# Halo columns in the FFN matmul, odd residual adds on GpSimd, and the final norm inside the FFN loop

**Profile.** How to read it: one execution, slowest core, us unless ns; L and a number is a source line. 1 busy time by engine, 2 the same in 40 slices (tenths; PEclk the granted TensorE clock), 3 DMA queues, 4 the chain that set the end, 5 groups by cost and what they waited for, 6 DMA issues and landing times.

```text
span 1652.2 us, 26110 instructions; the slowest of 8 cores (1636.5 to 1652.2 us)
## 1 busy us (share of the span) xinstructions
PE 1255.6 (76%) x7304; PEld 709.7 (43%) x7304; DVE 1008.2 (61%) x2098; ACT 789.7 (48%) x1726; POOL 202.5 (12%) x298
## 2 busy tenths in 40 slices
PE   0498798948487858488678787679899888888882
PEld 0153354527364646244334443334455444444440
DVE  1154454457475757455433335688888888888886
ACT  1222222135465656531333224776677666666663
POOL 1000000015162625200400000000100200000000
PEclk9999999977686858589899998899999999998995
DMA  9512111040300000690950000001151331200005
GB/s 170 128 42 92 51 42 42 26 80 2 66 2 15 2 1 2 103 257 1 135 56 1 1 1 1 1 1 14 17 67 14 38 47 14 26 1 1 1 1 203
DMA packets 82172, 72.99 MB, mean 44 GB/s; under 512 B 46832, under 2 KB 73584, under 8 KB 82032
## 3 DMA queue, kind: packets, MB, share of 16 engines
q0 software_dynamic: 61088, 36.48, 17.3%
q1 hardware_dynamic: 20944, 34.86, 6.8%
HBM read 99.41 MB, written 8.39 MB: 65 GB/s over the span
## 4 chain that ended last, share of the span: by engine, by line
PE 60%; ACT 14%; DVE 10%; DMA 7%; issue 6%; POOL 2%; DVEq 0%; ACTq 0%; POOLq 0%; SPq 0%
PE psall L235 59%; ACT arena L246 14%; DVE arena L257 6%; DMA arena<-xT 4%; DVE arena L249 4%; DMA arena<-tbh 2%; PE psall L238 2%; POOL arena L249 2%; DVE arena L262 1%; DVEq L107 0%; ACTq L107 0%; POOLq L107 0%; POOL arena L268 0%; SPq L268 0%; DVE arena L265 0%
## 5 line engine op out<-in xcount | busy, mean ns | idle before, releaser
L235 PE MATMUL psall<-arena 128*128 128x410 bf16 (+6 forms) x7016 | 1247.8, 338 | 345.8 <-ACT arena L246 211.6
L235 PEld LDWEIGHTS psall<-arena 128*128 128x128 bf16 x7016 | 690.5, 106 | 882.9 <-issue 483.6
L257 DVE SCALAR_TENSOR_TENSOR arena<-arena 128x410 f32<-128x410 f32 (+6 forms) x720 | 466.1, 649 | 251.0 <-ACT arena L246 195.9
L246 ACT ACTIVATE arena<-psall 128x410 f32<-128x410 f32 (+6 forms) x948 | 350.3, 408 | 532.7 <-PE psall L235 451.2
L246 ACT ACTIVATE arena<-arena 128x410 f32<-128x410 f32 (+7 forms) x692 | 404.6, 622 | 138.6 <-DMA arena<-xT 42.1
L249 DVE TENSOR_TENSOR arena<-psall,arena 128x256 f32<-128x256 f32 (+12 forms) x644 | 291.0, 473 | 138.6 <-PE psall L235 112.2
L249 DVE TENSOR_TENSOR arena<-arena 128x256 bf16<-128x256 bf16 (+5 forms) x362 | 154.2, 426 | 135.3 <-ACT arena L246 117.1
L249 POOL TENSOR_TENSOR arena<-arena 128x256 bf16<-128x256 bf16 (+3 forms) x212 | 138.7, 661 | 183.3 <-ACT arena L246 120.3
L268 POOL DMA_DIRECT2D arena<-w_up x44 | 40.2, 950 | 558.3 <-PE psall L235 558.0
L262 DVE CAST arena<-psall 128x416 bf16<-128x416 f32 (+3 forms) x72 | 43.2, 604 | 105.1 <-PE psall L235 97.0
L246 ACT ACTIVATE arena<-psall,arena 128x2 f32<-128x2 f32 (+3 forms) x79 | 33.1, 419 | 137.0 <-PE psall L235 132.8
(11 more groups left out here) (10 smaller groups left out, 5.6 us busy)
## 6 DMA issues: line engine op xcount, KB each, us to landing
arena<-xT SPq DMA_DIRECT2D x10, 1664.0 KB, 18.6
arena<-w_up POOLq DMA_DIRECT2D x44, 256.0 KB, 15.5
arena<-xT SPq DMA_DIRECT2D x4, 2016.0 KB, 10.3
yT<-arena SPq DMA_DIRECT2D x4, 1664.0 KB, 6.1
arena<-w_in POOLq DMA_DIRECT2D x6, 1024.0 KB, 35.3
arena<-w_down POOLq DMA_DIRECT2D x22, 256.0 KB, 16.4
arena<-tbh POOLq DMA_DIRECT2D x4, 576.0 KB, 12.6
arena<-w_xk POOLq DMA_DIRECT2D x1, 2048.0 KB, 19.4
```

The source lines that it names most:

```text
L235: return S.op("pe", lambda e: e.matmul(out, lhsT=lhsT, rhs=rhs, start=start, stop=stop), rd, wr)
L246: return S.op("act", lambda e: e.activation(out=out, in_=in_, func=func, **kw), rd, wr)
L257: return S.op("dve", lambda e: e.scalar_tensor_tensor(out=out, in0=in0, scalar=sc, in1=in1, op0=op0, op1=op1), rd, wr)
```

**Old kernel.**

| what | value |
|---|---|
| time, median of 2 runs (lowest to highest) | 1673.31 us (1657.46 to 1689.16) |
| the profiled execution: its time; the span of its slowest core | 1654.28 us; 1652.2 us |
| TensorE busy in the span | 1255.6 us (76%) |
| VectorE busy | 1008.2 us (61%) |
| ScalarE busy | 789.7 us (48%) |
| GpSimd busy | 202.5 us (12%) |
| from 1200 to 1300 us, inside the FFN: PE, DVE, ACT busy | 92.23, 86.26, 71.38 us |
| from 1400 to 1500 us: PE, DVE, ACT busy | 85.42, 84.89, 66.52 us |
| from 1600 to 1652 us, the end: PE, DVE, ACT busy | 19.02, 35.06, 19.16 us |

**Task.**

```python
def rms_norm(x, g):
    xf = x.astype(jnp.float32)
    y = xf * lax.rsqrt(jnp.mean(xf * xf, axis=-1, keepdims=True) + EPS)
    return (y * g.astype(jnp.float32)).astype(x.dtype)

def conv_ffn(h, w_up, w_ffn_conv, b_ffn_conv, w_down):
    up = causal_dwconv(h @ w_up, w_ffn_conv) + b_ffn_conv   # width 3: 2 earlier positions
    gate, val = jnp.split(up, 2, axis=-1)                   # 2816 channels each
    return (jax.nn.silu(gate) * val) @ w_down

...
        x = x + conv_ffn(rms_norm(x, g_ffn[l]), w_up[l], w_ffn_conv[l], b_ffn_conv[l], w_down[l])
    return rms_norm(x, g_final)
```

**Modification.** The up-projection computes each block with two extra columns to its left, so that nothing is carried over, and the first and the two other taps of the convolution read PSUM, without the copy to `U`. Of the eight residual adds of a step the four odd ones are copied out of PSUM by ScalarE and added by GpSimd. The final norm of block j follows the last down-projection of that block, inside the loop, with one output buffer in the place of two. `final_block` calls this helper, which is as before:

```diff
@@ -751,24 +751,22 @@
         hf_piece(0)
         hf_piece(1)
 
-        carry = A.alloc("carry", 44 * 2, F32)
-        carry3 = carry.v3(44)
-        MSET(carry.ap, 0.0, [carry])
-        carryb = []
-        for fc in range(44):
-            cb_ = Buf(f"carry{fc}", carry3[:, fc, :])
-            cb_.lastw = carry.lastw
-            carryb.append(cb_)
-        U = [A.alloc(f"U{i}", FBW + 2, F32) for i in range(4)]
+        TS(hf3[:, :, 0:2], hf3[:, :, 0:2], vcol(C_FLAG), ALU.mult, [hfp[0], vecs], [hfp[0]], s2=0.0, op1=ALU.add)
+        ost = A.alloc("ost", 8 * EBW, F32)
+        rsz = A.alloc("rsz", EBW, F32)
         tg = [A.alloc(f"tg{i}", FBW, F32) for i in range(2)]
         tv = [A.alloc(f"tv{i}", FBW, F32) for i in range(2)]
         sg = [A.alloc(f"sg{i}", FBW, F32) for i in range(2)]
         actb = [A.alloc(f"actb{i}", FBW, BF16) for i in range(10)]
-
-        uflip = [0]
+        xtmp = [A.alloc(f"xtmp{i}", FBW, F32) for i in range(3)]
+
+        def fblock(j):
+            o = 2 if j == 0 else j * FBW
+            n = (j + 1) * FBW - o
+            return o, n
 
         def ffn_up(k, pairs, j):
-            c0 = j * FBW
+            o, n = fblock(j)
             acts = []
             for pi, p in enumerate(pairs):
                 su, sd = pair_slot[p]
@@ -776,46 +774,59 @@
                 for half, fc in ((0, p), (1, 22 + p)):
                     pb, ph, _ = nextps()
                     for kc in range(8):
-                        MM(ph[:, 0:FBW], su[half].v3(8)[:, kc, :], hf3[:, kc, c0:c0 + FBW], kc == 0, kc == 7,
+                        MM(ph[:, 0:n + 2], su[half].v3(8)[:, kc, :], hf3[:, kc, o - 2:o + n], kc == 0, kc == 7,
                            [su[half], hf] + hfp[j:j + 2], [pb])
-                    u = U[uflip[0] % 4]
-                    uflip[0] += 1
-                    cb_ = carryb[fc]
-                    ACT(u.ap[:, 0:2], cb_.ap, AF.Copy, [cb_], [u])
-                    ACT(u.ap[:, 2:FBW + 2], ph[:, 0:FBW], AF.Copy, [pb], [u])
-                    if j == 0:
-                        ACT(u.ap[:, 2:4], ph[:, 0:2], AF.Copy, [pb, vecs], [u], scale=vcol(C_FLAG))
-                    ACT(cb_.ap, ph[:, FBW - 2:FBW], AF.Copy, [pb], [cb_])
                     t = (tg if half == 0 else tv)[pi % 2]
                     wc = C_WFC + fc * 3
-                    ACT(t.ap, u.ap[:, 0:FBW], AF.Identity, [u, vecs], [t], scale=vcol(wc), bias=vcol(C_BFC + fc))
-                    STT(t.ap, u.ap[:, 1:FBW + 1], vcol(wc + 1), t.ap, ALU.mult, ALU.add, [u, vecs, t], [t])
-                    STT(t.ap, u.ap[:, 2:FBW + 2], vcol(wc + 2), t.ap, ALU.mult, ALU.add, [u, vecs, t], [t])
+                    ACT(t.ap[:, 0:n], ph[:, 0:n], AF.Identity, [pb, vecs], [t], scale=vcol(wc), bias=vcol(C_BFC + fc))
+                    STT(t.ap[:, 0:n], ph[:, 1:n + 1], vcol(wc + 1), t.ap[:, 0:n], ALU.mult, ALU.add, [pb, vecs, t], [t])
+                    STT(t.ap[:, 0:n], ph[:, 2:n + 2], vcol(wc + 2), t.ap[:, 0:n], ALU.mult, ALU.add, [pb, vecs, t], [t])
                     res.append(t)
                 s_ = sg[pi % 2]
-                ACT(s_.ap, res[0].ap, AF.Silu, [res[0]], [s_])
+                ACT(s_.ap[:, 0:n], res[0].ap[:, 0:n], AF.Silu, [res[0]], [s_])
                 ab = actb[(k % 2) * 5 + pi]
-                TT(ab.ap, s_.ap, res[1].ap, ALU.mult, [s_, res[1]], [ab])
+                TT(ab.ap[:, 0:n], s_.ap[:, 0:n], res[1].ap[:, 0:n], ALU.mult, [s_, res[1]], [ab])
                 acts.append(ab)
             return acts
 
+        xflip = [0]
+
         def ffn_down(pairs, j, acts):
-            c0 = j * FBW
+            o, n = fblock(j)
             for oc in range(8):
                 pb, ph, _ = nextps()
                 for pi, p in enumerate(pairs):
                     su, sd = pair_slot[p]
-                    MM(ph[:, 0:FBW], sd.ap[:, oc * 128:(oc + 1) * 128], acts[pi].ap, pi == 0, pi == len(pairs) - 1,
+                    MM(ph[:, 0:n], sd.ap[:, oc * 128:(oc + 1) * 128], acts[pi].ap[:, 0:n], pi == 0, pi == len(pairs) - 1,
                        [sd, acts[pi]], [pb])
-                for (jb, l0, cnt, do) in xcols(F0 + c0, FBW):
-                    TT(xres3[jb][:, oc, l0:l0 + cnt], ph[:, do:do + cnt], xres3[jb][:, oc, l0:l0 + cnt], ALU.add,
-                       [pb, xres[jb]], [xres[jb]])
+                if oc % 2 == 0:
+                    for (jb, l0, cnt, do) in xcols(F0 + o, n):
+                        TT(xres3[jb][:, oc, l0:l0 + cnt], ph[:, do:do + cnt], xres3[jb][:, oc, l0:l0 + cnt], ALU.add,
+                           [pb, xres[jb]], [xres[jb]])
+                else:
+                    xt = xtmp[xflip[0] % 3]
+                    xflip[0] += 1
+                    ACT(xt.ap[:, 0:n], ph[:, 0:n], AF.Copy, [pb], [xt])
+                    for (jb, l0, cnt, do) in xcols(F0 + o, n):
+                        TT(xres3[jb][:, oc, l0:l0 + cnt], xt.ap[:, do:do + cnt], xres3[jb][:, oc, l0:l0 + cnt], ALU.add,
+                           [xt, xres[jb]], [xres[jb]], eng="pool")
+
+        def final_block(j):
+            lo = max(32, j * EBW)
+            n = (j + 1) * EBW - lo
+            l0 = lo - j * EBW
+            norm_stats(xres3[j][:, :, l0:l0 + n], 8, n, 1024.0, [xres[j]], sq, lnb, rsz)
+            o3 = ost.ap[:, 0:8 * n].rearrange("p (a b) -> p a b", a=8)
+            for c in range(8):
+                STT(o3[:, c, :], xres3[j][:, c, l0:l0 + n], vcol(C_GFIN + c), rsz.ap[:, 0:n], ALU.mult, ALU.mult,
+                    [xres[j], vecs, rsz], [ost])
+            DMA("sp", yT.rearrange("(c p) t -> p c t", p=128)[:, :, lo - 32:lo - 32 + n], o3, [ost], [], outsem[j % 2])
 
         steps = []
         p0 = 0
         for gi, gsz in enumerate(GROUPS):
             for j in range(NFB):
-                steps.append((list(range(p0, p0 + gsz)), j, j == NFB - 1))
+                steps.append((list(range(p0, p0 + gsz)), j, j == NFB - 1, gi == len(GROUPS) - 1))
             p0 += gsz
         nl = [NSLOT]
         done_pairs = [0]
@@ -829,31 +840,20 @@
                 nl[0] += 1
 
         prev = None
-        for k, (pairs, j, last) in enumerate(steps):
+        for k, (pairs, j, last, lastg) in enumerate(steps):
             if k + 2 < NEB:
                 hf_piece(k + 2)
             acts = ffn_up(k, pairs, j)
             if prev is not None:
-                ffn_down(prev[0], prev[1], prev[3])
+                ffn_down(prev[0], prev[1], prev[4])
                 after_down(prev[0], prev[2])
-            prev = (pairs, j, last, acts)
-        ffn_down(prev[0], prev[1], prev[3])
+                if prev[3]:
+                    final_block(prev[1])
+            prev = (pairs, j, last, lastg, acts)
+        ffn_down(prev[0], prev[1], prev[4])
+        final_block(prev[1])
 
         CK(6)
-        A.release(rsf, hf, carry, *U, *tg, *tv, *sg, *actb)
-        ost = [A.alloc(f"ost{i}", 8 * EBW, F32) for i in range(2)]
-        rsz = A.alloc("rsz", EBW, F32)
-        for j in range(NEB):
-            lo = max(32, j * EBW)
-            n = (j + 1) * EBW - lo
-            l0 = lo - j * EBW
-            norm_stats(xres3[j][:, :, l0:l0 + n], 8, n, 1024.0, [xres[j]], sq, lnb, rsz)
-            o3 = ost[j % 2].ap[:, 0:8 * n].rearrange("p (a b) -> p a b", a=8)
-            for c in range(8):
-                STT(o3[:, c, :], xres3[j][:, c, l0:l0 + n], vcol(C_GFIN + c), rsz.ap[:, 0:n], ALU.mult, ALU.mult,
-                    [xres[j], vecs, rsz], [ost[j % 2]])
-            DMA("sp", yT.rearrange("(c p) t -> p c t", p=128)[:, :, lo - 32:lo - 32 + n], o3, [ost[j % 2]], [], outsem[j % 2])
-
 
     try:
         record()
```

**Predicted.** The prediction took VectorE's conv stretch and residual adds to fill the whole FFN step, with TensorE waiting. It summed 1654.3 + 7 (FFN) + 24 (final norm in the loop) to about 1685 us, between 1650 and 1715 us.

**Outcome.** The kernel now needs 0.95% more time.

The changed kernel is slightly slower: median 1670.61 us against 1657.88 us for the kernel before, which was measured again beside it; ratio 1.0095, 95% interval [1.0065, 1.0124]. Medians are over all executions, ratios over the fast ones alone, without those in which the cores of one die show a lower granted clock and take longer. The direction is as forecast and the time lies in the range, but both terms of the sum are off, in opposite directions, and partly cancel.

A forecast was written before the change was run, and what follows sets the result against it.

The forecast's parts named there:

- both terms of the sum: FFN steps, +7 us over 25, and the final norm inside the loop, +24 us, added to 1654.3 us.
- the reason given for the larger term: Final norm in the loop, +24 us: VectorE waits out each block's chain, then scales, before its next conv work.
- the FFN term: FFN steps: less conv waiting against waits for GpSimd adds, net +0.3 us a step, +7 us over 25.
- The conv chain in the FFN: VectorE's conv stretch, 15.6 us for four pairs: instructions need about 13.7 us, some 1.7 us of waiting can go.
- The adds on GpSimd: Residual adds: VectorE waits three times a step, 1.5 us each against about 0.7 us on VectorE, adding some 2 us.
- The norm in the loop: Final norm: four blocks at about 13.3 us cost 53 us in the loop, take 29 us off the end: +24 us.

**Why the prediction was right, and where its terms were not.**

The forecast was 1685 us and a small loss, and 1670.61 us with a ratio of 1.0095 came out. It was the sum of the time before, +7 us for the FFN and +24 us for the final norm inside the loop. The sign of the whole and the reason given for the larger term hold; two sizes do not, and the FFN term has the wrong sign. Below, a step is one group of four or five channel pairs over one block of positions (25 in all), and times of steps are read between the starts of VectorE's residual adds on core 3.

**The main cause.** The final norm inside the loop costs 2.5%, some 42 us, and that is more than all the rest of the change gains (1.6%, 26 us). With the norm alone moved back behind the loop the kernel takes 1634.04 us, ratio 0.9843 [0.9774, 0.9912] to the kernel before, in the place of 1670.61 us. In the loop each block stops VectorE for about 9.8 us behind the last GpSimd add, squares, sums, a table load, logarithm and exponential, and then holds it 5.9 us for the scaling; a step of 19.6 us becomes 35.6 to 36.1 us, three times. It is the wait, for by far the larger part, and not the work: with the norm's work issued one step later, so that the chain runs under other instructions (and with two table loads fewer), the stretch from step 21 to the end takes 121.3 us in the place of 157.3, and 119.0 us with the norm behind the loop. Two steps there still hold a block's scaling and take 28.0 and 27.5 us. Nor is it the function tables: with logarithm and exponential left out, and no table change in the loop, 1663.44 us remain.

**The conv chain in the FFN: right.** The forecast was that VectorE sets the step, that its conv instructions need about 13.7 us for four pairs, and that 1.7 us of waiting a step can go (its own figures, 15.6 less 13.7 us, give 1.9). With only the taps from PSUM and the extra columns kept, the mean conv stretch falls from 15.18 to 13.39 us, the mean step of four pairs from 20.80 to 18.96 us, and the kernel takes 1605.54 us, ratio 0.9696 [0.9669, 0.9723], about 50 us less than before. Over 25 steps the 1.7 us say 43 us; on core 3 the adds of steps 1 to 24 lie 45 us closer together, and the stretch from the last add ahead of the FFN to those of step 1 is 6.5 us shorter.

**The adds on GpSimd: oversized.** The forecast charged 2 us a step: three waits of 1.5 us against 0.7 us each (which is 2.4 us, rounded down), and that made the FFN term +7 us. Measured are 0.6 us a step: the adds of a step take 6.15 us in the mean, and 5.57 us with the taps alone kept and all adds on VectorE. VectorE waits 1.23 us in the mean for an add, not 1.5 us, and four of its adds are gone while it waits for only three: 3 x 1.23 less 4 x 0.7 is 0.9 us, near the 0.6 us measured. What the forecast had not seen lies outside the ordinary steps: 5.4 us in the second step, where ScalarE's copies for GpSimd delay the squares of the FFN's input norm, and, with the norm behind the loop, 7.4 us at the end, where they delay the squares of the first block of the final norm (4.6 us of VectorE standing) and the adds themselves are slower. In all the adds on GpSimd cost 1.5%, 24 us: with all adds back on VectorE, and the norm still in the loop, the kernel takes 1646.11 us in the place of 1670.61. The FFN term was therefore not +7 but -50 + 24 = -26 us.

**The norm in the loop: undersized.** The forecast charged 53 us for four blocks, 13.3 us each, and took 29 us off the end, +24 us. Measured against the kernel with the norm moved back behind the loop, the four blocks cost 63.8 us, about 16 us each (107.3 less 58.6 us for three of them, 15.1 us for the fourth), and the end behind the adds of the last step gets shorter by 25.4 us (52.6 to 27.2 us): +38 us on core 3, and 42 us by the ratios. The term that was too small is the block in the loop. Its chain was read off the end of the kernel before as 7.3 us, and 7.4 us of it are there in the loop too, from the start of the squares to the scaling without the table load. But there the last GpSimd add (1.06 us) and a table load (1.28 us) stand in it, and SiLU's table has to be loaded again behind the scaling (0.7 to 0.8 us of waiting for VectorE).

The FFN term was 33 us too high and the norm term 14 to 18 us too low. That the total came out within 15 us was luck to the extent that these cancel, and so was the sign: with the FFN term as measured and 24 us for the norm, the sum would have been about no change.

The page "ScalarE: Activation LUTs" of the Trainium skill, section "What ACT_TABLE_LOAD costs", gives 1283 ns for a load and about 1380 ns of drain with it, 2.66 us for a switch. The trace agrees on the load (1283 ns mean). It does not show the drain: the logarithm begins 0.01 us behind the load (1590.36 + 1.28 to 1591.65), with the norm one step later a load begins 0.02 us behind the activation ahead of it (1529.55 + 0.51 to 1530.08), and leaving both switches of a step out shortens it by 1.8 us.

**What to carry to other kernels.**

Overlap is a matter of where an instruction stands in its engine's order, not of the loop it is in: a chain that crosses four engines, issued right behind its producer and ahead of the loop's next work, makes each of them wait for the whole chain (here VectorE 9.8 and TensorE 9.7 us a block). Issue its pieces where each input is already there, a step later if need be. And count both sides: four blocks that left a pipelined tail took 25.4 us off it, some 6.4 us each, because there the chain ran under the scaling, and cost 63.8 us where it stood bare.

**What else the runs showed.**

TensorE's granted clock differs with the waits. Windows of core 3 (us; busy us and count of PE, PEld, DVE, ACT, POOL; granted clock; DMA share; GB/s), ten ordinary steps of the kernel before:

```profile
1309.19:1517.23 208.04, 180.63 (x960) 95.45 (x960) 175.02 (x345) 137.38 (x376) 12.78 (x17) 0.93 0.22 25
```

and, of the changed kernel, ten ordinary steps and the three with the norm:

```profile
1290.54:1486.27 195.73, 173.22 (x963) 90.89 (x962) 143.78 (x274) 87.39 (x160) 60.59 (x93) 1.00 0.26 29
1505.58:1612.89 107.31, 63.83 (x314) 30.90 (x313) 58.89 (x109) 45.96 (x63) 13.71 (x24) 0.84 0.13 47
```

The granted clock is 0.93, a mix of its two levels (1.2 and 2.4 GHz), in the steps before, where TensorE stands 2.66 us for VectorE's adds; it is 1.00, the full 2.4 GHz, in the changed kernel's ordinary steps, where its longest wait is some 1.4 us; and it is 0.84 over the three steps in which it stands 9.7 us before each block's sums. In the steps VectorE sets the time, with hardly a gap once the taps read PSUM, so the clock is taken here for a consequence and not the cause; no run holds it apart.

VectorE and GpSimd slowed each other in one pairing of instructions and not in another. With the norm one step later, GpSimd's pair of adds took 1.78 us beside the scaling, against 1.19 and 1.20 us for the same shape just before, and the scaling of 384 columns 6.23 us, against 5.67 us alone; both tensor inputs of that scaling are in SBUF. The next block shows the same: 1.69 against 1.05 us for the pair, 6.37 against 5.94 us for the scaling. Beside the conv taps, which read one input from PSUM, the pair of 398 columns kept its 1.05 us. The page "SBUF — State Buffer" of the Trainium skill, section "Who interferes with whom", says that an instruction of VectorE with two SBUF inputs contends with a GpSimd instruction that reads SBUF; these rows agree.

The taps lose nothing by reading PSUM: a tap of 410 columns took 640 ns in the mean with one input in PSUM and 646 ns in the kernel before, with both in SBUF.
